# A two-layer streaming encoder on eight cores: five changes of order, and the later weights multiplied in plain fp32

## The chip, the cores and the metric

The kernel runs on the eight cores of one Trainium2 chip, the same program on each with its own rows. The metric is the device time of the slowest core in microseconds. Seven cores take 74 rows each of the 512-row prompt; the eighth takes the 32-row sample with its caches. The cores exchange nothing.

## What is computed

Everything is fp32 and d is 2048. Layer 0 takes h = rmsnorm(x) * (1 + scale) + shift, where shift, scale and gate come from silu(c) @ w_ada + b_ada (the "modulation"). One projection of h feeds differential attention (8 heads; the weights are softmax1 - lambda * softmax2) and latent attention (8 heads over a 512-wide latent plus a 64-wide rotary key). A key is visible if its chunk of 64 frames isn't later than the query's. The heads, normed and gated, go through w_out:

```
o = jnp.concatenate([o_a.reshape(b, s, W_A), o_b.reshape(b, s, W_B)], axis=-1) * jax.nn.silu(gate)
return o @ w_out, new_rows
```

x takes gate * y on top. Layer 1 is a pool mixer:

```
u, gate = jnp.split(h @ w_in, 2, axis=-1)
m = jnp.einsum('bsgc,gcd->bsgd', d, w_grp).reshape(b, s, W_C) * scale
y = (m * jax.nn.silu(gate)) @ w_out
```

d is a trailing mean over 2, 4, 8 or 16 rows, minus u. A last RMSNorm closes it. New keys, values, latents, rotary keys and pool rows are outputs too.

## The kernel before

**Rows and weights.** A core works on M = 89 query rows (74 of its own and a halo of 15) and R = 512 key rows. All weights stream once from HBM, in 439 units of 128 partitions by 1024 fp32 (512 KiB). SyncE alone issues these loads, in the order of the units, into eleven slots `raw`; a load waits until TensorE is done with the unit that had the slot eleven before (`s.before`, L667 to 669).

**Order.** `build_schedule` writes one list of steps, and each engine walks it in order and does its part. Units are steps; between them stand `h`, `modT` (called `expand` in the planner), `turn`, `scores`, `most`, `exp`, `norm`, `weightsT`, `values` and so on. Every engine's queue is thus in the order of this list, and an engine that waits holds back all that comes after.

**Split weights.** For most weights (`SPLIT_KINDS`) ScalarE copies the unit to `w_hi` in fp32r (L996) and VectorE takes the rest, raw minus high, to `w_lo` (L1170). The activation has a high and a low part as well, and TensorE does three fp32r matmuls for each 128 rows of the contraction: high by high, high by low, low by high (L801 to 803). `plan_ahead` puts these splits into the two engines' queues up to LEAD = 8 units early. The output projection (`out`), and in layer 1 `u`, `pg`, `grp` and `pout`, work so too, with M columns of activation as the fixed operand and 512 columns of weights streaming. A unit is two such 128-row blocks. `og`, `h1`, `d` and `y` are the activations; each has a `_hi` and a `_lo`.

**Modulation.** A chunk (`ada`) has eight units in plain fp32. The condition vector stands in one column of a 32-wide fixed operand, and the unit's four pieces of 256 columns go to four column groups of the array at once (L770 to 775). ScalarE copies the bank, then `modT` turns the rows to columns with four small matmuls (L836). There are 24 chunks: 8 for shift and scale of layer 0 come first, 16 are in `late`. Of those one follows at once, ADA_EARLY - 1 = 8 are spread over the projections, and 7 over attention.

**The first stage.** `h(j)` makes four of the sixteen 128-row blocks of h. Between the modulation chunks stand the units `K(0..2, j-1)`, which need them.

**Attention.** Iteration i of a loop over 16 softmaxes (8 differential heads, then 8 latent ones): `scores(i)`, `most(i)` (the maximum, VectorE), `norm(i-1)`, fill, `values(i-3)`, fill, `turned(i-2)` (transposes the weights, which ScalarE copies to `pt`), fill, `exp(i)` (ScalarE). A fill takes small projections, modulation chunks and the first units of `out`. `scores(i)` waits for `exp(i-1)`, whose banks it writes. Latent scores end in a bf16 matmul that adds the mask (L926).

**After attention.** The rest of `out`, sums to x, `norm1`, `h1T` (transposes xn, VectorE and ScalarE make h1), then u and pg of four groups, `pool`, `grp`, `yT`, and `pout`.

The lines of the units that the change names, before it:

```
mm(dst, a_hi[:, at, 0:M], wh[:, ws], k == 0, False)
mm(dst, a_hi[:, at, 0:M], wl[:, ws], False, False)
m = mm(dst, a_lo[:, at, 0:M], wh[:, ws], False, k == n_k - 1)
```

Of the kernel before, what the change touches and what calls it, by code (L numbers as in the profile page):

```python
# [16 lines left out]
P = 128  # L17
# [40 lines left out]
SPLIT_KINDS = ("K", "V", "C", "P", "q", "cq", "gate", "out", "u", "pg", "grp", "pout")  # L58
# [4 lines left out]
ADA_EARLY = 9  # L63
# [45 lines left out]
def build_schedule():  # L109
# [90 lines left out]
    for n_a, a in enumerate(late):  # L200
        chunks.append(chunk_units("ada", a) + ([lambda n_a=n_a: expand(late[n_a - 1])] if n_a else []))
# [8 lines left out]
    for j in range(4):  # L210
        for p in range(8):
# [100 lines left out]
    def values(s):  # L312
# [10 lines left out]
        if values_done[0] == HEADS:  # L323
            later.append(lambda: add("square_o"))
            for a in range(2):
                later.append(lambda a=a: lane("subln", 7, a=a))
                for kind in ("subln_root", "subln_gate", "subln_high", "subln_low"):
                    later.append(lambda a=a, kind=kind: add(kind, a=a))
# [6 lines left out]
    fills = 3 * (len(sm) + 2)  # L335
# [15 lines left out]
    for i in range(len(sm) + 3):  # L351
# [12 lines left out]
        if i > len(sm):  # L364
            take(output, 2)
        if i < len(sm):
            add("exp", soft=sm[i])
# [23 lines left out]
    for j in range(4):  # L391
        if j == 1:
            expand(late[-1])
        first = 0 if j == 3 else 4
        for p in range(first, 8):
# [4 lines left out]
    add("norm1")  # L400
    lane("h1T", 7, j=0)
    lane("h1T", 4, j=1)
    add("h1_low", j=0)

    between = {0: [lambda: add("h1_low", j=1)], 1: [lambda: lane("h1T", 7, j=2)], 2: [lambda: add("h1_low", j=2)],
               3: [lambda: lane("h1T", 4, j=3)], 4: [lambda: add("h1_low", j=3)]}
    grp = []
    for g in range(4):
        for p in range(8):
            unit("u", g, p)  # L410
            if g == 0:
                for go in between.get(p, []):
                    go()
            if p == 2:
# [52 lines left out]
class Tally:  # L467
# [5 lines left out]
    def after(self, ins):  # L473
# [12 lines left out]
          ("given_p", (P, NK)), ("weights", (len(UNITS), P, UNIT)))  # L486
# [5 lines left out]
def program(nc, i, o):  # L492
    keep = ExitStack()
    with keep:
# [57 lines left out]
        og_hi = sb("og_hi", [P, KT, M], F32R, X)  # L552
        og_lo = sb("og_lo", [P, KT, M], F32R, X)
        sb("x_rest", [P, HEADS * NK + KB * HEADS * P - 3 * D - 2 * KT * M], scope=X)
# [21 lines left out]
        h1_hi = sb("h1_hi", [P, KT, M], F32R, H)  # L576
        h1_lo = sb("h1_lo", [P, KT, M], F32R, H)
        u = sb("u", [M + STATE, D], scope=H)
        pg = sb("pg", [M, D], scope=H)
        d_hi = sb("d_hi", [P, KT, M], F32R, H)  # L580
# [1008 lines left out]
```

## Time and profile before

| | us |
|---|---|
| median of 3 runs | 1026.14 (1018.57 to 1101.17) |
| the profiled execution | 1021.39 |
| its span on the slowest core, 6 | 1019.7 |
| the other cores' spans | 999.7 to 1017.1 |
| TensorE busy | 819.4 (80%) |
| VectorE busy | 439.3 (43%) |
| ScalarE busy | 362.6 (36%) |
| HBM read | 244.74 MB, 242 GB/s over the span |

The profile is of one execution. PE is TensorE's matmuls and PEld its weight loads, DVE is VectorE, ACT ScalarE, POOL GpSimd; SPq is SyncE's queue, which issues the weight loads. PEclk is the clock that TensorE was granted, as a share of 2.4 GHz; it has the levels 1.0 and 0.5, and a mean lies between. A plain fp32 matmul leaves two records, an fp32r matmul one. A record lasts from its start to the modelled end of its drain, so the distance between starts is what a matmul costs in a row of them. Times in the rows are us from the span's start. Line L740 is the helper that issues every matmul, and L752 that for transposes, so groups go by the names of the tiles.

### The profile page before, as it was taken

The page shows a single profiled execution, that of the slowest core. Times are in us where ns is not written, and L with a number is a line of the kernel's source. Part 1 is how long each engine was busy: PE and PEld are TensorE (multiplying, and loading weights), DVE is VectorE, ACT ScalarE, POOL GpSimd, SP SyncE. Part 2 cuts the span into 40 slices and gives each one's busy share as a digit, 9 for nine tenths or more (in the row PEclk, how much of TensorE's full clock was granted, in tenths as well). Part 3 has the DMA queues.
Part 4 walks back from the last instruction along what each step waited for, and adds up shares of the span by engine and source line. Part 5 has one row for each costly group of instructions (what it writes and reads, how often), then busy time and mean ns, then how long its engine had stood idle before and what let it go on. Part 6 is the DMA issues. An engine that isn't in the chain of part 4 may idle for free.

```text
span 1019.7 us, 14117 instructions; the slowest of 8 cores (999.7 to 1019.7 us)
## 1 busy us (share of the span) xinstructions
PE 819.4 (80%) x4918; PEld 584.6 (57%) x4918; DVE 439.3 (43%) x560; ACT 362.6 (36%) x510; POOL 24.3 (2%) x49
## 2 busy tenths in 40 slices
PE   0549778799997999999977788687979589998950
PEld 0117556577765677777634665465767356666530
DVE  3241441544343444334133221214337668887860
ACT  3211221233343334233112321212235657776730
POOL 2000000300000000000010000000000000000000
PEclk9969879799998999999986968888979889999985
DMA  8997887898978579689744755404587869999920
GB/s 205 335 323 266 294 293 265 294 282 263 296 268 273 177 265 296 241 271 311 265 131 170 263 168 199 154 18 142 217 268 245 269 196 324 334 333 329 342 102 25
DMA packets 67980, 247.58 MB, mean 243 GB/s; under 512 B 8428, under 2 KB 8504, under 8 KB 66960
## 3 DMA queue, kind: packets, MB, share of 16 engines
q1 hardware_dynamic: 64728, 235.19, 69.6%
q0 software_dynamic: 3184, 11.49, 4.2%
q8 instruction: 41, 0.67, 0.3%
q14 instruction: 27, 0.22, 0.1%
HBM read 244.74 MB, written 1.91 MB: 242 GB/s over the span
## 4 chain that ended last, share of the span: by engine, by line
PE 65%; DMA 13%; ACT 6%; issue 6%; DVE 5%; SPq 1%; DVEq 0%; ACTq 0%
PE banks L740 63%; DMA w_raw<-in_weights 13%; ACT w_hi L996 2%; PE banks L752 2%; DVE w_lo L1170 1%; ACT pd L1082 1%; SPq L669 1%; ACT pm L1086 1%; DVE pd L1333 0%; DVE xT L1221 0%; DVE h_lo L1230 0%; DVE xT L1225 0%; DVE st L1297 0%; ACT L1125 0%; ACT L1086 0%
## 5 line engine op out<-in xcount | busy, mean ns | idle before, releaser
L1170 DVE TENSOR_TENSOR w_lo<-w_raw,w_hi 128x1024 fp32r<-128x1024 f32 x233 | 280.4, 1223 | 243.5 <-ACT w_hi L996 240.8
L996 ACT ACTIVATE w_hi<-w_raw 128x1024 fp32r<-128x1024 f32 x233 | 243.1, 1056 | 256.7 <-DMA w_raw<-in_weights 153.0
L740 PE MATMUL banks<-h_hi,w_hi 128*128 128x512 f32 (+1 forms) x336 | 137.6, 410 | 39.6 <-DVE h_lo L1230 33.6
L740 PE MATMUL banks<-h_lo,w_hi 128*128 128x512 f32 (+1 forms) x336 | 135.1, 402 | 0.0
L740 PE MATMUL banks<-h_hi,w_lo 128*128 128x512 f32 (+1 forms) x336 | 134.5, 400 | 0.0
L740 PE MATMUL banks<-w_raw,cond 128*32 128x256 f32 x1536 | 102.9, 412 | 38.5 <-DMA w_raw<-in_weights 37.8
L740 PE MATMUL banks<-w_hi,h_hi 128*89 128x512 f32 x240 | 98.2, 409 | 8.9 <-DVE h_lo L1393 8.6
L740 PEld LDWEIGHTS banks<-h_hi,w_hi 128*128 128x128 f32 (+1 forms) x336 | 65.0, 194 | 60.1 <-issue 45.2
L740 PEld LDWEIGHTS banks<-w_raw,cond 128*32 128x32 f32 x1536 | 47.2, 115 | 86.0 <-issue 62.4
L740 PE MATMUL banks<-w_hi,h_lo 128*89 128x512 f32 x240 | 96.2, 401 | 0.0
L740 PE MATMUL banks<-w_lo,h_hi 128*89 128x512 f32 x240 | 95.9, 400 | 0.0
L740 PEld LDWEIGHTS banks<-h_hi,w_lo 128*128 128x128 f32 (+1 forms) x336 | 64.7, 193 | 15.4
L740 PEld LDWEIGHTS banks<-h_lo,w_hi 128*128 128x128 f32 (+1 forms) x336 | 65.1, 194 | 14.3
L740 PE MATMUL banks<-ckvT,qlp 128*89 128x272 f32 x128 | 40.7, 472 | 24.1 <-ACT pm L1086 20.7
L740 PEld LDWEIGHTS banks<-w_hi,h_hi 128*89 128x89 f32 x240 | 38.0, 158 | 26.0 <-issue 10.8
L740 PEld LDWEIGHTS banks<-w_hi,h_lo 128*89 128x89 f32 x240 | 37.9, 158 | 19.1 <-issue 1.0
L740 PEld LDWEIGHTS banks<-w_lo,h_hi 128*89 128x89 f32 x240 | 38.1, 159 | 16.4 <-issue 0.6
L740 PEld LDWEIGHTS banks<-ckvT,qlp 128*89 128x89 f32 x128 | 23.7, 194 | 37.3 <-issue 31.9
L1003 ACT ACTIVATE ada_rows<-banks 128x256 f32<-128x256 f32 x24 | 9.0, 375 | 77.1 <-PE banks L740 77.1
L1300 DVE TENSOR_REDUCE st<-banks 89x1 f32<-89x544 f32 x8 | 5.8, 721 | 62.6 <-PE banks L740 62.6
L740 PEld LDWEIGHTS banks<-c_sel,ada_rows 128*128 128x128 f32 x192 | 24.1, 197 | 10.2 <-issue 10.1
L740 PE MATMUL banks<-kT,qT 64*89 64x272 f32 x64 | 13.9, 520 | 17.6 <-ACT pd L1082 16.4
(224 smaller groups left out, 848.1 us busy)
## 6 DMA issues: line engine op xcount, KB each, us to landing
w_raw<-in_weights SPq DMA_DIRECT2D x439, 512.0 KB, 8.6
xT<-in_xT SPq DMA_DIRECT2D x4, 1024.0 KB, 14.0
v_p<-in_given_v POOLq DMA_DIRECT2D x5, 512.0 KB, 22.8
kT<-in_given_k POOLq DMA_DIRECT2D x4, 544.0 KB, 7.2
given_c<-in_given_c POOLq DMA_DIRECT2D x1, 1024.0 KB, 13.2
x<-in_x_rows POOLq DMA_DIRECT2D x1, 712.0 KB, 5.3
scale_b<-in_scale_pool POOLq DMA_DIRECT2D x1, 712.0 KB, 5.9
gfin_b<-in_gfin POOLq DMA_DIRECT2D x1, 712.0 KB, 10.9
```

The source lines that it names most:

```text
L669: sp.dma_start(raw[:, s.slot], i["weights"][s.unit]).then_inc(raw_in[s.slot], 16)
L740: return pe.matmul(out, lhsT, rhs, start=start, stop=stop)
L752: m = pe.transpose(dst[0:width, q * n_rows:(q + 1) * n_rows], src[:, q * width:(q + 1) * width], c["ident"][0:n_rows, 0:n_rows])
L996: act.activation(hi[:, w.high], raw[:, w.slot], ACT.Copy).then_inc(w_upper, 1)
L1003: act.activation(ada_rows[:, s.nth % 2, :], PS[:, s.bank, 0:AW], ACT.Copy).then_inc(row_free[s.bank], 1)
L1082: ins = act.activation(halves(pd[0:M, f.buffer, e, 0:NK]), PS[0:M, 2 * e:2 * e + 2, 0:HALF], ACT.Exp, bias=t[:, 2 + e:3 + e], scale=DIFF_S ...
L1086: act.activation(halves(pm[0:M, f.buffer, 0:NK]), PS[0:M, 0:2, 0:HALF], ACT.Exp, bias=t[:, 2:3], scale=MLA_SCALE, accum_out=t[:, 4:5]).the ...
L1170: dve.tensor_tensor(lo[:, w.slot], raw[:, w.slot], hi[:, w.high].bitcast(F32), ALU.subtract).then_inc(w_lower, 1)
L1300: mine.after(dve.tensor_reduce(t[:, 0:1], PS[0:M, 0:2, 0:HALF], AX.XY, ALU.max))
```

## The change

- Loop over attention: `exp(i)` stands right behind `most(i)`, then fill, `norm(i)`, `turned(i-1)`, fill, `values(i-2)`, fill. It has one iteration less.
- ADA_EARLY goes from 9 to 7, two chunks follow the first stage at once instead of one, six stay in attention, and the last two (of GATE1) stand behind `norm1`.
- `K(0..2, j-1)` stand behind parts 1, 4 and 7 of SHIFT0's chunk.
- The mask of latent attention goes into the unused 64 rows of `kpeT` and `qpeT`, which the loads fill; the bf16 matmul goes.
- `modT` takes two matmuls with both columns of `sel`, instead of four.
- `out`, `u`, `pg`, `grp` and `pout` use the raw weights in plain fp32, with the activation in three column groups of 32, 32 and 25 rows. Their splits, and the low parts of og, h1, d and y, go.

```diff
-SPLIT_KINDS = ("K", "V", "C", "P", "q", "cq", "gate", "out", "u", "pg", "grp", "pout")
+SPLIT_KINDS = ("K", "V", "C", "P", "q", "cq", "gate")
+FULL_KINDS = ("out", "u", "pg", "grp", "pout")
-ADA_EARLY = 9
+ADA_EARLY = 7
-    for n_a, a in enumerate(late):
+    for n_a, a in enumerate(late[:-2]):
...
-            if j and p == 7:
-                unit("K", 0, j - 1)
...
-            if j and p == 3:
-                unit("K", 1, j - 1)
-            if j and p == 7:
-                unit("K", 2, j - 1)
-    for n_g, go in enumerate(chunks.pop()):
-        go()
-        if n_g == 2:
-            expand(SHIFT0[3])
-            add("h", j=3)
+            if j and p in (1, 4, 7):
+                unit("K", p // 3, j - 1)
+    for n_c in range(2):
+        for n_g, go in enumerate(chunks.pop()):
+            go()
+            if n_c == 0 and n_g == 2:
+                expand(SHIFT0[3])
+                add("h", j=3)
...
-    for i in range(len(sm) + 3):
+    for i in range(len(sm) + 2):
         if i < len(sm):
             add("scores", soft=sm[i])
             add("most", soft=sm[i])
-        if 1 <= i < len(sm) + 1:
-            add("norm", soft=sm[i - 1])
+            add("exp", soft=sm[i])
         fill(i)
-        if i >= 3:
-            values(sm[i - 3])
+        if i < len(sm):
+            add("norm", soft=sm[i])
+        if 1 <= i <= len(sm):
+            turned(sm[i - 1])
         fill(i)
-        if 2 <= i < len(sm) + 2:
-            turned(sm[i - 2])
+        if i >= 2:
+            values(sm[i - 2])
         fill(i)
...
-        if i < len(sm):
-            add("exp", soft=sm[i])
...
     add("norm1")
+    for go in chunk_units("ada", late[-2]):
+        go()
     lane("h1T", 7, j=0)
     lane("h1T", 4, j=1)
-    add("h1_low", j=0)
+    expand(late[-2])
+    for go in chunk_units("ada", late[-1]):
+        go()
...
-                    pool.memset(qpeT[DQK:P], 0.0).then_inc(pe_zero, 1)
+                    pool.dma_start(qpeT[DQK:P], i["q_rows"]).then_inc(given_T_in, 16)
...
+            FULL_OF = {"out": og, "u": h1, "pg": h1, "grp": d, "pout": y}
...
-                        ws = slice(kk * COL, (kk + 1) * COL)
-                        dst = PS[0:M, s.bank, :]
-                        mm(dst, a_hi[:, at, 0:M], wh[:, ws], k == 0, False)
-                        mm(dst, a_hi[:, at, 0:M], wl[:, ws], False, False)
-                        m = mm(dst, a_lo[:, at, 0:M], wh[:, ws], False, k == n_k - 1)
+                        for tile in range(-(-M // TW)):
+                            rows = slice(TW * tile, min(TW * tile + TW, M))
+                            m = mm(PS[rows, s.bank, :], act_of[:, at, rows], wr[:, kk * COL:(kk + 1) * COL], k == 0, k == n_k - 1)
...
-                    for q in range(4):
-                        m = mm(PS[:, s.bank, q:q + 1], ada_rows[:, s.nth % 2, q % 2 * P:(q % 2 + 1) * P], c["sel"][:, q // 2:q // 2 + 1], True, True)
+                    for q in range(2):
+                        m = mm(PS[:, s.bank, q:q + 3:2], ada_rows[:, s.nth % 2, q * P:(q + 1) * P], c["sel"][:], True, True)
...
-                            mm(dst, qpeT[:, f.x, :], kpeT[:, keys], False, False)
-                            m = mm(dst, maskq[:, 0:M], maskk[:, keys], False, True)
+                            m = mm(dst, qpeT[:, f.x, :], kpeT[:, keys], False, True)
```

## Rows read from the trace of the kernel before

**Rows 1.** Busy time by stretch: PE, PEld, DVE, ACT, POOL, clock, DMA share, GB/s

```profile
186.00:515.70 329.70, 312.29 (x1781) 232.84 (x1781) 129.48 (x144) 110.45 (x151) 10.08 (x19) 0.97 0.83 264
515.70:755.40 239.70, 187.10 (x1321) 137.80 (x1321) 69.25 (x131) 58.61 (x120) 4.69 (x8) 0.84 0.50 171
755.40:802.90 47.50, 47.45 (x242) 35.62 (x241) 32.11 (x36) 27.34 (x35) 0.00 (x0) 0.96 0.81 272
802.90:815.40 12.50, 1.45 (x9) 1.21 (x9) 5.44 (x11) 6.71 (x12) 1.58 (x3) 0.67 0.67 217
815.40:982.80 167.40, 159.43 (x712) 107.45 (x712) 135.97 (x131) 117.35 (x131) 1.51 (x3) 0.97 0.90 298
860.00:880.00 20.00, 20.00 (x92) 13.73 (x91) 17.99 (x18) 15.66 (x18) 0.00 (x0) 1.00 1.01 333
```

**Rows 2.** The page's DMA issues: count, size of one, us to landing

```profile
w_raw<-in_weights SPq DMA_DIRECT2D x439, 512.0 KB, 8.6
```

**Rows 3.** Timeline of PE in the output projection: start, us, engine, line, instruction

```profile
796.45 0.39 PE L740 MATMUL banks<-w_hi,og_hi 128*89 128x512 f32 x1
796.68 0.39 PE L740 MATMUL banks<-w_lo,og_hi 128*89 128x512 f32 x1
```

**Rows 4.** Timeline of PE: mask of latent scores, modulation chunk, the modT behind

```profile
703.47 0.28 PE L740 MATMUL banks<-maskk,maskq 128*89 128x272 bf16 x1
703.68 3.66 PE L740 MATMUL banks<-w_raw,cond 128*32 128x256 f32 x64
707.27 1.05 PE L740 MATMUL banks<-c_sel,ada_rows 128*128 128x1 f32 x8
```

**Rows 5.** Timeline of PE: plain fp32 latent scores, undivided, and the next group

```profile
721.86 2.00 PE L740 MATMUL banks<-ckvT,qlp 128*89 128x272 f32 x8
723.70 0.62 PE L740 MATMUL banks<-kpeT,qpeT 128*89 128x272 f32 x2
```

**Rows 6.** Groups of instructions by line: count, busy us, mean ns, idle before

```profile
L1170 DVE TENSOR_TENSOR w_lo<-w_raw,w_hi 128x1024 fp32r<-128x1024 f32 x233 | 280.4, 1223 | 243.5 <-ACT w_hi L996 240.8 <-DVE mod L1183 0.7 <-DVE pg L1403 0.5
```

**Rows 7.** Timeline from the last output matmul to the first of u

```profile
802.45 0.40 PE L740 MATMUL banks<-w_hi,og_lo 128*89 128x512 f32 x1
...
808.69 1.44 PE L752 MATMUL banks<-c_ident,pg 89*128 89x89 f32 x8 [5.84 <-ACT pg L1130]
...
811.44 1.22 DVE L1170 TENSOR_TENSOR w_lo<-w_raw,w_hi 128x1024 fp32r<-128x1024 f32 x1 [3.70 <-ACT w_hi L996]
...
815.39 0.70 PE L740 MATMUL banks<-w_hi,h_hi 128*89 128x512 f32 x1 [5.26 <-DVE h_lo L1393]
```

**Rows 8.** Timeline of one latent head, from its maximum to the next scores

```profile
649.82 0.72 DVE L1300 TENSOR_REDUCE st<-banks 89x1 f32<-89x544 f32 x1 [4.59 <-PE banks L740]
...
654.73 2.38 DVE L1333 RECIPROCAL pd<-pd 128x356 f32<-128x356 f32 x1 [0.17 <-DVE mod L1183]
...
659.10 1.28 ACT L1086 ACT_TABLE_LOAD   x1
660.40 0.71 ACT L1086 ACTIVATE pm<-banks,st 89x544 f32<-89x544 f32 x1
...
661.34 1.18 PE L740 MATMUL banks<-ckvT,qlp 128*89 128x272 f32 x2 [6.61 <-ACT pm L1086]
```

**Rows 9.** Waits of PE in 516 to 755: us in total, times, longest

```profile
PE banks L740 <- ACT pm L1086: 20.7, 7, 6.6
PE banks L740 <- ACT pd L1082: 16.4, 7, 4.7
...
PE banks L740 <- DVE rope L1272: 2.9, 1, 2.9
```

**Rows 10.** The chain that ended last, first stage: start, us, what

```profile
111.53 16.75 PE banks L740 x104
...
128.81 9.19 DMA w_raw<-in_weights
...
185.93 51.27 PE banks L740 x216
```

More of the change, by code:

```diff
@@ L326, in values @@
                 later.append(lambda a=a: lane("subln", 7, a=a))
-                for kind in ("subln_root", "subln_gate", "subln_high", "subln_low"):
+                for kind in ("subln_root", "subln_gate", "subln_copy"):
                     later.append(lambda a=a, kind=kind: add(kind, a=a))
@@ L333, in values @@
             later.reverse()
-    fills = 3 * (len(sm) + 2)
+    fills = 3 * (len(sm) + 1)
     ada_even = [len(chunks) / fills, 0.5]
@@ L413, in build_schedule @@
                     go()
+                if p == 2:
+                    expand(late[-1])
             if p == 2:
@@ L485 @@
           ("given_k", (P, HEADS, NK)), ("given_v", (P, KB, HEADS * P)), ("given_c", (P, KB, LORA)), ("given_cT", (P, LT, EXTRA)),
-          ("given_p", (P, NK)), ("weights", (len(UNITS), P, UNIT)))
+          ("given_p", (P, NK)), ("q_rows", (DQK, HEADS, M)), ("weights", (len(UNITS), P, UNIT)))
 OUTS = (("y", (M, D)), ("k", (HEADS, P, M)), ("v", (M, HEADS * P)), ("ckv", (M, LORA)), ("kpe", (DQK, M)), ("pool", (2, STATE, D)))
@@ L754, in turn4 @@
                 return m
-            H_OF = {"q": (h_hi, h_lo), "cq": (h_hi, h_lo), "gate": (h_hi, h_lo), "out": (og_hi, og_lo), "u": (h1_hi, h1_lo),
-                    "pg": (h1_hi, h1_lo), "grp": (d_hi, d_lo), "pout": (y_hi, y_lo)}
+            H_OF = {"q": (h_hi, h_lo), "cq": (h_hi, h_lo), "gate": (h_hi, h_lo)}
+            FULL_OF = {"out": og, "u": h1, "pg": h1, "grp": d, "pout": y}
             for s in STEPS:
@@ L782, in _ @@
                         k = 2 * s.part + kk
+                        ws = slice(kk * COL, (kk + 1) * COL)
+                        dst = PS[0:M, s.bank, :]
+                        mm(dst, a_hi[:, k, 0:M], wh[:, ws], k == 0, False)
+                        mm(dst, a_hi[:, k, 0:M], wl[:, ws], False, False)
+                        m = mm(dst, a_lo[:, k, 0:M], wh[:, ws], False, k == KT - 1)
+                    m.then_inc(unit_done, 1)
+                elif s.kind in FULL_OF:
+                    act_of = FULL_OF[s.kind]
+                    for kk in range(2):
+                        k = 2 * s.part + kk
                         n_k = 4 if s.kind == "grp" else KT
@@ L1108, in _ @@
                     act.activation(rso, rso, ACT.Sqrt).then_inc(so_std, 1)
-                elif s.kind == "subln_high":
+                elif s.kind == "subln_copy":
                     act.wait_ge(o_gated, s.a + 1)
                     act.wait_ge(out_done, 16 * EARLY_STORES)
-                    act.activation(og_hi[:, 4 * s.a:4 * s.a + 4], oT[:, 4 * s.a:4 * s.a + 4], ACT.Copy).then_inc(o_upper, 1)
+                    act.activation(og[:, 4 * s.a:4 * s.a + 4], oT[:, 4 * s.a:4 * s.a + 4], ACT.Copy).then_inc(og_ready, 1)
                 elif s.kind == "uv":
@@ L1130, in _ @@
                             act.activation(xn[:, cs], x[:, cs], ACT.Copy, scale=ss[:, 0, 6:7]).then_inc(xn_ready, 1)
-                elif s.kind == "h1T":
-                    act.wait_ge(h1_full, s.j + 1)
-                    act.activation(h1_hi[:, 4 * s.j:4 * s.j + 4], h1_t[:, s.j % 2], ACT.Copy).then_inc(h1_upper, 1)
                 elif s.kind == "u" and s.last:
@@ L1336, in _ @@
                     dve.tensor_tensor(oT[:, heads], oT[:, heads], gT[:, heads], ALU.mult).then_inc(o_gated, 1)
-                elif s.kind == "subln_low":
-                    heads = slice(4 * s.a, 4 * s.a + 4)
-                    dve.wait_ge(o_upper, s.a + 1)
-                    dve.wait_ge(out_done, 16 * EARLY_STORES)
-                    dve.tensor_tensor(og_lo[:, heads], oT[:, heads], og_hi[:, heads].bitcast(F32), ALU.subtract).then_inc(og_ready, 1)
                 elif s.kind == "uv":
@@ L1470, in tables @@
             "rope": np.stack([np.tile(cos.T, (2, 1)), np.tile(sin.T, (2, 1))], axis=1), "cosq": cos[:M], "sinq": sin[:M],
-            "maskq": maskq, "maskk": maskk, "poolB": pool}
+            "maskq": maskq, "maskk": maskk, "q_rows": np.repeat(maskq[DQK:P, None, :], HEADS, axis=1), "poolB": pool}
 def lay_out(f):
@@ L1577 @@
         own = dict(shared, **tables(core), **rows_of_core(f, core))
+        own["given_p"][DQK:P] = own["maskk"][DQK:P]
         in_maps.append({"in_" + k: np.ascontiguousarray(v) for k, v in own.items()})
```

62 lines of the change are left out of this document (18 added, 44 removed).

## The prediction

> **What bounds the kernel now.** I read the spans first (core 6 is the slowest, 1019.7 us; its execution took 1021.39 us on the clock of the runs, 1.7 us around the span), then the chain of waits, then busy time by stretch. The chain falls into six stages; [rows 1] give those from B on. **A** (to 186.0): modulation and the first K products. **B** (186.0 to 515.7): the projections, PE busy 312.3 of 329.7. **C** (515.7 to 755.4): attention, PE busy only 187.1 of 239.7 at a mean clock of 0.84, DMA at half load. **D** (755.4 to 802.9): the end of attention and 20 units of the output projection, PE never idle. **F** (802.9 to 815.4): the norm, PE nearly idle. **E** (815.4 to 982.8): the pool layer, 104 units. After that comes an unchanged tail of 37 us of norm and stores. In E the engine that sets the pace is the DMA: in its middle 333 GB/s at a share of 1.01 [rows 1], so a unit of 512 KiB [rows 2] takes 524,288 B / 333 GB/s = 1.57 us, and the stage as a whole takes 167.4/104 = 1.61 us a unit. PE is close behind it.
>
> **The change part by part.**
>
> *A unit's price on PE.* Split: six fp32r matmuls that start 0.23 us apart [rows 3], 1.38 us a unit. Unsplit: the only plain fp32 work in column groups is the modulation, where 64 records, eight units of four groups by 256 columns, follow each other until the next group begins 3.59 us on (3.45 without the last one's drain) [rows 4]: 0.431 us for 256 columns with all groups side by side. A new unit streams two times 512 columns, in three groups side by side: 4 x 0.431 = 1.72 us. The undivided form gives nearly the same: 8 records over 272 columns take 1.84 us [rows 5], 0.43 a record of 512 columns, 1.73 a unit. So the unit becomes 0.35 us dearer on PE, and crosses the DMA's 1.57.
>
> A page's rule speaks against that price. The Trainium skill, "TensorE: Matmul & The Clock Gate", Part 3, gives three column groups of 32 over 512 columns a speedup of 2.38, not 3. By it a unit would cost 1.72 x 3/2.38 = 2.17 us, an estimate; [rows 4] show four groups in a long row of units at no such loss, so the sum goes by them.
>
> *E.* 104 units x 1.72 = 179, plus other PE work. Before, PE was busy 159.4 [rows 1], of which 143 were units; of the remaining 16 I take 12 as work and 4 as slow clock at the start. Plus 2 for the wait before the last yT, which stays. 193 against 167.4: **+26**. ACT and DVE lose their 104 high and low parts (DVE 1.22 us each [rows 6]), but PE hides both engines, so this returns nothing.
>
> *D.* PE-bound already: 20 x 0.35 = **+7**.
>
> *F.* Two modulation chunks (16 units) now stand here, and h1 has no high and low part. PE ended at 802.85, transposed at 808.7, and the first u began at 815.4, because h1 sat behind a w_lo [rows 7]. Now h1 is ready near 811, but 16 units lie ahead of u(0,0). Eleven slots: about eleven of them are loaded when D ends, the others and u wait for slots and DMA. PE does the first eight in 3.5 us, the next eight after the second turn and modT near +9, ending near +12.6; u's weights, the 17th unit, land near +12 (6 x 1.57 after the first slots come free, and some 2 us of landing). At the slow clock the second eight take 7 and u starts at +16. Before it was +12.5. **+1**, bounds -1 and +4. DMA, idle a third of this stretch before, is the cover; without it the 16 units cost 25 us.
>
> *C.* Before, exp(i) stands last in its iteration, so ACT does the pt copy of an older head first, and the next scores find nothing else between. [rows 8] show it: the maximum was taken at 649.8, the exp ran at 660.4 (behind transposes, pt, a gate step and a table load), and the scores waited 6.6 us. PE waits of this kind sum to 20.7 + 16.4 us [rows 9]. With exp directly behind the maximum, its 2 to 3.5 us lie beside the fills, turned(i-1) and values(i-2). The engines' own work: a clock of 0.84 between full and half means 32% of the stretch, 77 us, at the lower level; taking half of it as excess, PE's work at the full clock is between 187.1 - 38 = 149 (all of it busy) and 187.1 - 12 = 175 (the 53 idle us all in it). I take 165, as the sequence is dense where the clock is full. Off it: the bf16 mask, 16 matmuls of about 0.21 (703.47 to 703.68 [rows 4]), 3.4; one modulation chunk, 3.45; modT at two matmuls instead of four, 1.05 to 0.55 [rows 4], 4. On it: 12 out units x 0.35, 4. That is 158. On top I keep 25 of idle and slow clock: the first two heads have little to cover exp with (twice 3), the qpeT and rope loads (2.9 before [rows 9]; q_rows adds 0.2 MB to POOL's queue in place of a memset), the sublayer norm's table loads and reciprocals of 2.4 us (8), the rest DMA landings. 183 against 239.7: **-57**, bounds -77 (5 left over) and -20 (the stall stays half as large). Out units no longer need ACT and DVE in this stage, so no exp waits behind a split whose weights haven't landed. 73 units need 115 us of DMA, less than 183.
>
> *B.* Two chunks less of modulation: 16 units x 0.43 = 6.9. modT halves for 6 and goes for 2: 5. Of about 17 us of idle, 3 go with the bursts of eight that emptied the slots: together about **-14**, bounds -8 and -22.
>
> *A.* K(0) moves two units later in the stream, so it reaches PE 2 x 1.6 = 3.1 us later. A later period is a loop: slot free, 9.2 us of load, split, h, PE 16.8 [rows 10]. K(0)'s load now waits for the K(2) before it, 5 us later, but then finds the queue nearly empty: a difference below 1 us a period. The second modulation chunk ahead of K(.,3) takes h(3) out of the way, but adds 8 loads of 1.6 us; K(0,3) begins near 189 instead of 185.9. **+3**, bounds 0 and +8.
>
> Sum: 1021.4 + 3 - 14 - 57 + 7 + 1 + 26 = 987.4. The median of the runs shown, 1026.14, is one that lies 0.5% above this execution, the lowest 0.3% below it; I say **988 us**.
>
> **The rivals.**
>
> 1. *The attention stalls only change their name.* PE then waits for norm, pt or a landing where it waited for exp. For it: after 8 fast modulation units DMA needs 12.6 us to refill, and the norm parts sit in the same two queues. Against: the waits on exp are 37 of the stage's 53 idle us [rows 1, 9]. C gives 25 and B 5: 1021.4 + 3 - 5 - 25 + 7 + 1 + 26 = **1028**. This is also the case in which the reordering doesn't do what it says.
>
> 2. *Slower: the column groups don't run fully side by side over 512 columns*, or PE is held below full clock once it streams fp32 without a pause. Place: all 136 unsplit units. It decides from a unit price of 1.72 + (1041.8 - 987.4)/136 = 2.12 us on. At 2.17 the sum is 987 + 136 x 0.45 = **1048**. Against: the clock reads 1.00 in 860 to 880 with PE busy all 20 us [rows 1], and [rows 4]. The same page, Part 1, has a peak-current limit of 13/16 of the clock once three cores of a die are dense; by it a unit takes 1.72 x 16/13 = 2.12 us, an estimate. This trace, with eight cores dense, grants 1.00 there.
>
> 3. *Unsplit units cost PE no more than the DMA.* The groups share one moving stream and no run of before has three of them. If a unit costs 1.6 or less, E stays at 167 and D gains: 987 - 26 - 4 = **957**. Against: both nearby rows give 1.72.
>
> **How the numbers follow.** Forecast 0.64, rival 1 0.17, rival 2 0.10, rival 3 0.09. The forecast's own range is 968 to 1008: the bounds of C and B, which don't all fall one way. The range that holds 8 in 10 leaves out rival 2 and the far side of 1 and 3: **955 to 1030**. Under 2% nothing is told from no change; against the profiled execution that is 1001 to 1042. Faster: nine tenths of the forecast, rival 3, a little of rival 1: 0.70. Same: the forecast's upper end and most of rival 1: 0.20. Slower: 0.10.
>
> **What would show it.** Records of w_raw with h1 or og that make a unit 1.72 us; E near 193 with PE, not DMA, full and DMA near 0.9; scores that begin without a wait on pd and pm from the third head on; PE idle in C under 25 us and its clock over 0.92; first u about 13 us after the last out; K(0,3) near 189. It is wrong if the unit's price lies over 2 us, or if C stays over 215.

## The result

| | before | after |
|---|---|---|
| median of 16 runs, us | 1023.01 | 1030.07 |
| the profiled execution | 1021.39 | 1030.53 |
| its slowest core's span | 1019.7 | 1029.0 |

The ratio is 1.0077, with a 95% interval of 1.006 to 1.0094. The forecast was 988 us, a ratio of 0.966. The kernel became 0.8% slower, less than the 2% from which the forecast counts a difference; 1030.07 lies at the very edge of the range (955 to 1030), on the wrong side of before. In some executions one die stands at a lower granted clock and takes longer (1122.86 and 1145.92 us for the changed kernel): ratios and stages leave such executions out, and of the profile of experiment 1, where the dies differ by 1%, attention isn't compared.

The stages of the prediction, each as the median over the eight cores of one profiled execution (A ends at the first matmul of K(0,3), B at the first scores, C and D at the last `out` matmul, F at the first u, E at the last `pout`):

| us | A | B | C + D | F | E | tail | span |
|---|---|---|---|---|---|---|---|
| before | 184.3 | 326.8 | 281.8 | 12.7 | 166.8 | 37.4 | 1009.9 |
| after | 204.4 | 319.7 | 245.4 | 21.0 | 195.7 | 37.6 | 1024.2 |
| difference | +20.1 | -7.1 | -36.4 | +8.3 | +28.9 | +0.2 | +14.3 |
| forecast | +3 | -14 | -50 | +1 | +26 | 0 | -34 |
| missed by | 17 | 7 | 14 | 7 | 3 | 0 | 48 |

The parts of a row are medians by themselves, so they add up to the span only within a microsecond.

No single step carries the miss: A has 17 of the 48 us, C + D 14, B and F 7 each. Kernels that share a stage differ in it by some us (A: 204.4 after, 200.9 and 199.1 in experiments 5 and 1; B: 326.8 before, 334.4 in experiment 10), so A and B are read to within 5 to 8 us; E repeats within 2.5. The stages of the slowest core (B, C + D, F, E, and the middle of E), as windows (the stretch, its length, then busy time and instructions of PE, PEld, DVE, ACT and POOL, PE's granted clock, the DMA share and GB/s):

```profile
203.96:526.75 322.79, 302.27 (x1613) 225.46 (x1613) 130.42 (x141) 112.41 (x151) 4.30 (x8) 0.97 0.79 254
526.75:774.52 247.77, 225.52 (x1638) 143.95 (x1641) 60.12 (x127) 51.77 (x120) 4.51 (x8) 0.91 0.59 202
774.52:795.68 21.16, 13.03 (x141) 6.07 (x136) 4.02 (x10) 5.30 (x10) 1.57 (x3) 0.76 1.00 306
795.68:991.38 195.70, 193.81 (x1340) 57.75 (x1340) 11.90 (x19) 14.43 (x28) 1.51 (x3) 0.99 0.83 278
840.00:860.00 20.00, 20.00 (x142) 6.44 (x139) 0.00 (x0) 1.66 (x3) 0.00 (x0) 1.00 0.80 260
```

Against [rows 1]: the pool layer (fourth line, and its middle in the fifth) has PE full and DMA at 0.80, where DMA was at 1.01 before; the bound has changed hands. Attention (second line) has only 22 us of idle time left, but stands at a clock of 0.91. PE's waits over the whole execution (what PE waited for: us, times, longest):

```profile
PE banks L738 <- ACT ada_rows L1007: 42.9, 5, 13.8
...
PE banks L738 <- DVE w_lo L1171: 11.5, 7, 3.4
...
PE banks L738 <- DVE pd L1327: 4.8, 1, 4.8
PE banks L738 <- ACT pd L1086: 4.7, 1, 4.7
...
PE banks L738 <- ACT pm L1090: 1.8, 2, 1.2
```

The waits on ACT's pm and pd, 20.7 and 16.4 us before [rows 9], are down to 1.8 and 4.7, with 4.8 on VectorE's pd beside them. The largest wait is a new one, on the copy of a modulation bank, 42.9 us.

Where it sits is seen in the chain of waits of the first stage (start, us, what):

```profile
80.02 24.30 PE banks L738 x140
104.38 6.16 DMA w_raw<-in_weights
110.62 1.06 ACT w_hi L1000
...
120.65 24.47 PE banks L738 x140
...
187.56 13.63 DMA w_raw<-in_weights
```

and in the timelines of that moment, of ScalarE and PE (start, us, engine, operation, tiles; in brackets the idle time before it and what ended it):

```profile
110.62 1.06 ACT L1000 ACTIVATE w_hi<-w_raw 128x1024 fp32r<-128x1024 f32 x1 [11.43 <-DMA w_raw<-in_weights]
116.67 2.62 ACT L1061 ACTIVATE h_hi<-xT 128x512 fp32r<-128x512 f32 x4 [5.00 <-DVE xT L1226]
119.19 1.04 ACT L1000 ACTIVATE w_hi<-w_raw 128x1024 fp32r<-128x1024 f32 x1
120.14 0.36 ACT L1007 ACTIVATE ada_rows<-banks 128x256 f32<-128x256 f32 x1
120.65 1.93 PE L738 MATMUL banks<-w_raw,cond 128*32 128x256 f32 x16 [12.08 <-ACT ada_rows L1007]
```

PE stands still for 12.1 us in front of the *modulation* chunk that comes before K(0), because ScalarE hasn't copied the previous chunk's bank out. ScalarE's queue holds, in this order, the split of K(0) (`w_hi`; its load landed at 110.6), `h_hi`, the split of K(1), and then `ada_rows`. The kernel before has the same queue at this place:

```profile
102.84 1.06 ACT L996 ACTIVATE w_hi<-w_raw 128x1024 fp32r<-128x1024 f32 x1 [7.83 <-DMA w_raw<-in_weights]
108.89 2.62 ACT L1057 ACTIVATE h_hi<-xT 128x512 fp32r<-128x512 f32 x4 [5.00 <-DVE xT L1225]
111.42 1.04 ACT L996 ACTIVATE w_hi<-w_raw 128x1024 fp32r<-128x1024 f32 x1
112.36 0.36 ACT L1003 ACTIVATE ada_rows<-banks 128x256 f32<-128x256 f32 x1
111.53 0.76 PE L740 MATMUL banks<-h_hi,w_hi 128*128 128x512 f32 x1 [6.72 <-DVE h_lo L1230]
```

There the copy is as late, but nobody waits for it: PE's next step is K(0), which needs only `h`, and K(0) starts at 111.53, before the copy. With K(0) at the third step of the chunk, two units of the chunk (the x16) stand in front of it, and they need the bank. A period grows from 35.4 to 40.0 us. And at 187.6, behind the second chunk that was put after the stage, K(0,3) has its slot and waits another 13.6 us for its load.

### The profile page after: what moved, and what is told of

Read it like the earlier page. It is cut to its first block, busy times and chain, and to the rows that moved or that the text cites. A ratio compares the mean times of both kernels' runs of the same rounds, so it can differ in the third digit from the quotient of the medians.

```text
span 1029.0 us, 14792 instructions; the slowest of 8 cores (1007.3 to 1029.0 us)
## 1 busy us (share of the span) xinstructions
PE 852.8 (83%) x5622; PEld 502.3 (49%) x5622; DVE 272.9 (27%) x406; ACT 224.0 (22%) x370; POOL 24.1 (2%) x49
## 4 chain that ended last, share of the span: by engine, by line
PE 70%; DMA 14%; DVE 4%; ACT 4%; issue 4%; SPq 1%; DVEq 0%; ACTq 0%
PE banks L738 68%; DMA w_raw<-in_weights 14%; PE banks L750 2%; ACT w_hi L1000 1%; DVE w_lo L1171 1%; ACT h_hi L1061 1%; ACT pd L1086 1%; DVE st L1298 1%; DVE pd L1334 0%; SPq L667 0%; DVE xT L1222 0%; DVE xT L1226 0%; DVE st L1301 0%; DVE x L1370 0%; DVE ckv_p L1267 0%
## 5 line engine op out<-in xcount | busy, mean ns | idle before, releaser
L738 PE MATMUL banks<-w_raw,cond 128*32 128x256 f32 x1536 | 112.3, 433 | 84.9 <-DMA w_raw<-in_weights 42.2
L1171 DVE TENSOR_TENSOR w_lo<-w_raw,w_hi 128x1024 fp32r<-128x1024 f32 x97 | 118.1, 1224 | 195.6 <-ACT w_hi L1000 195.1
L1000 ACT ACTIVATE w_hi<-w_raw 128x1024 fp32r<-128x1024 f32 x97 | 102.1, 1058 | 193.1 <-DMA w_raw<-in_weights 128.0
L738 PE MATMUL banks<-w_raw,h 128*32 128x512 f32 (+1 forms) x768 | 115.2, 601 | 1.3 <-ACT u L1136 0.9
L738 PEld LDWEIGHTS banks<-h_hi,w_hi 128*128 128x128 f32 (+1 forms) x336 | 65.1, 194 | 32.5 <-issue 17.4
L738 PEld LDWEIGHTS banks<-h_lo,w_hi 128*128 128x128 f32 (+1 forms) x336 | 65.1, 194 | 14.4
L738 PEld LDWEIGHTS banks<-w_raw,h 128*32 128x32 f32 (+1 forms) x768 | 29.1, 109 | 75.6 <-issue 74.4
L738 PE MATMUL banks<-w_raw,og 128*32 128x512 f32 (+1 forms) x384 | 58.0, 595 | 0.0
L738 PE MATMUL banks<-w_raw,y 128*32 128x512 f32 (+1 forms) x384 | 55.1, 592 | 0.0
L738 PE MATMUL banks<-w_hi,h_hi 128*89 128x512 f32 x112 | 46.0, 410 | 0.0
L738 PE MATMUL banks<-w_lo,h_hi 128*89 128x512 f32 x112 | 44.8, 400 | 0.0
L738 PE MATMUL banks<-w_hi,h_lo 128*89 128x512 f32 x112 | 44.8, 400 | 0.0
L738 PE MATMUL banks<-pt,ckv_p 128*128 128x178 f32 x160 | 27.7, 335 | 4.8 <-DVE pd L1327 4.8
## 6 DMA issues: line engine op xcount, KB each, us to landing
v_p<-in_given_v POOLq DMA_DIRECT2D x5, 512.0 KB, 31.8
kT<-in_given_k POOLq DMA_DIRECT2D x4, 544.0 KB, 14.4
```

Source lines behind the costliest of these rows:

```text
L738: return pe.matmul(out, lhsT, rhs, start=start, stop=stop)
L1000: act.activation(hi[:, w.high], raw[:, w.slot], ACT.Copy).then_inc(w_upper, 1)
L1171: dve.tensor_tensor(lo[:, w.slot], raw[:, w.slot], hi[:, w.high].bitcast(F32), ALU.subtract).then_inc(w_lower, 1)
```

## The experiments

All ratios are to the kernel before, run on the same chip. Experiments 1 to 4, 5 to 8 and 9 to 12 ran on one chip each, where the kernel before had medians of 1027.8, 1020.9 and 1026.4 us, so kernels of different groups are compared by ratio. "..." marks where a diff is cut. Periods are from one first K(0) to the next, medians of the cores.

**1. The order alone.** The kernel after with its weights split as before; everything else of the change is in.

```diff
-SPLIT_KINDS = ("K", "V", "C", "P", "q", "cq", "gate")
-FULL_KINDS = ("out", "u", "pg", "grp", "pout")
+SPLIT_KINDS = ("K", "V", "C", "P", "q", "cq", "gate", "out", "u", "pg", "grp", "pout")
...
```

> The changes of order, the mask in the key rows and the two-matmul modT, with every weight still split. Theory P (the unsplit units cost what their PE time says, 1.72 against 1.38 us, and that is what eats the gain of the order): the pool stage falls back from 196 to about 167 us, the output projection's 32 units from 1.72 to 1.38, the first stage keeps its 18 us of loss; in all about 990 us, ratio 0.97. Rival S (the unsplit weights freed ScalarE and VectorE in attention, and without that the exp is late again): attention and output projection give 25 instead of 50 us, about 1015 us, ratio 0.99.

Measured: 998.17 us, ratio 0.9732 (0.9695 to 0.9769). A is 199.1, its period 38.8, F 23.9: the two losses of the order are there without the unsplit weights, and E is back at 168.5. That is 8 us over the 990 of the first theory and well under the 1015 of its rival.

**2. Unsplit weights alone**, in the order of before.

```diff
-SPLIT_KINDS = ("K", "V", "C", "P", "q", "cq", "gate", "out", "u", "pg", "grp", "pout")
+SPLIT_KINDS = ("K", "V", "C", "P", "q", "cq", "gate")
+FULL_KINDS = ("out", "u", "pg", "grp", "pout")
...
```

> The order of before, mask matmul and four-matmul modT as before; only out, u, pg, grp and pout unsplit in three column groups. Theory P: 104 units that were paced by the DMA at 1.61 now by PE at 1.72 plus other PE work, +26 to +29; 32 output units +0.34 each, +11; minus some 5 for h1 and exp that no longer sit behind splits: about 1055 us, ratio 1.03. Rival S: the freed engines give attention 15 us or more, about 1038 us, ratio 1.015.

Measured: 1053.79 us, ratio 1.0251 (1.0202 to 1.03). E +28.0, F -4.2, C + D only +1.4, B +6.0. The 32 units of C and D cost nothing here: PE's idle time in the stage falls from 50 to 41 us, which is about the 11 us that they add, and its waits on pm and pd from 37.1 to 27.6. So the product of the two parts, 0.9732 x 1.0251 = 0.998, is 1% better than both together.

**3. K units back at their old places** in the kernel after.

```diff
+            if j and p == 7:
+                unit("K", 0, j - 1)
...
-            if j and p in (1, 4, 7):
-                unit("K", p // 3, j - 1)
+            if j and p == 3:
+                unit("K", 1, j - 1)
+            if j and p == 7:
+                unit("K", 2, j - 1)
```

> The changed kernel with the units K(0..2, j-1) back at their old places; everything else stays. Theory L (first stage: the new place puts the load of K(0) behind the K(2) before it, and ScalarE waits for that load ahead of h and ahead of the copy of the modulation rows, so PE stands still before the next modulation chunk): periods fall from 40.5 back to 35.3 us, about 1014 us, 0.985 of the changed kernel. Rival C (the second modulation chunk ahead of K(.,3) is what costs): 1027 us, periods unchanged or the time returned in the next stage.

Measured: 1023.3 us, ratio 0.9959 (0.994 to 0.9979), 1.2% under the kernel after. A falls by 16.1 us to 188.3, its period to 35.3. The chain of waits shows the old loop again:

```profile
75.76 16.41 PE banks L742 x100
...
92.70 9.39 DMA w_raw<-in_weights
...
110.88 27.93 PE banks L742 x200
```

Against the 204.4 of the kernel after, the old places give back 16 us of the 20; against the 199.1 and 200.9 of the two other kernels with its first stage, 11 and 13. The expectation was a whole of 0.985 of the changed kernel, or 0.997 by the rival; it is 0.988, as B came out 3.1 us longer. What is left of A's loss lies in the last period, which is 42.2 against 39.0 before.

**4. The splits seven units early instead of eight**, in the kernel after. One unit less was to put `h` in front of K(0)'s split.

```diff
-LEAD = 8
+LEAD = 7
```

> The changed kernel with LEAD = 7: the split of K(0) then stands behind h in the queues of ScalarE and VectorE, since the unit is exactly eight ahead; all other splits also come one unit later. Theory L: h no longer waits for a load, the periods of the first stage fall to 32 us or less, bounded by 19 units of 1.6 us; about 1008 us. Rival D (the loop of slot and load alone sets the period, the split's place is nothing): 1028 to 1032 us.

Measured: 1029.26 us, ratio 0.9998 (0.9973 to 1.0023). A is 193.5, 11 us less, its period 37.8, half way. The wait on `ada_rows` falls only from 41.9 to 36.7 us in the stage. ScalarE's timeline says why: `h_hi` now comes first (106.94 to 109.56) and K(0)'s split behind it, but then stands K(1)'s split, which waits for its own load until 114.18, and only then `ada_rows`, at 115.14. K(1) is exactly seven units ahead of the copy, so its split still goes first. The theory that freeing `h` brings the periods to 32 is refuted, and so is its rival, by which the place of the split is nothing: the whole is at the rival's 1028 to 1032, but A is 11 us shorter.

**5. Undivided fp32**, in the kernel after: one matmul with 89 columns of activation instead of three groups.

```diff
-                        for tile in range(-(-M // TW)):
-                            rows = slice(TW * tile, min(TW * tile + TW, M))
-                            m = mm(PS[rows, s.bank, :], act_of[:, at, rows], wr[:, kk * COL:(kk + 1) * COL], k == 0, k == n_k - 1)
+                        m = mm(PS[0:M, s.bank, :], act_of[:, at, 0:M], wr[:, kk * COL:(kk + 1) * COL], k == 0, k == n_k - 1)
```

> The changed kernel with each unsplit block as one matmul over all 89 columns instead of three column groups. Theory U (a plain fp32 record of 512 columns takes 0.43 us either way): unit 1.72 to 1.73 us, within 0.3% of the changed kernel's time. Rival V (the column groups hide weight loads that an undivided matmul shows): unit 1.8 us or more, 10 us slower.

Measured: 1033.21 us, ratio 1.0111 (1.0072 to 1.015); after was at 1.0077, so the whole can't be told apart. The stage can: E is 191.8 against 195.7. PE's timeline of the kernel after:

```profile
842.76 1.11 PE L738 MATMUL banks<-c_ident,mod 128*89 128x128 f32 x8
843.80 10.49 PE L738 MATMUL banks<-w_raw,h 128*32 128x512 f32 x72
854.23 1.13 PE L738 MATMUL banks<-pool_b,u 104*128 104x89 f32 x8
855.28 8.78 PE L738 MATMUL banks<-w_raw,h 128*32 128x512 f32 x60
...
936.61 53.84 PE L738 MATMUL banks<-w_raw,y 128*32 128x512 f32 x375
```

and of this one:

```profile
847.09 1.04 PE L738 MATMUL banks<-c_ident,mod 128*89 128x128 f32 x8
847.97 10.46 PE L738 MATMUL banks<-w_raw,h 128*89 128x512 f32 x24
858.26 1.02 PE L738 MATMUL banks<-pool_b,u 104*128 104x89 f32 x8
859.12 8.75 PE L738 MATMUL banks<-w_raw,h 128*89 128x512 f32 x20
```

A unit has 12 records in three groups and 4 undivided. 72 records and 24 records are both six units, in 10.49 and 10.46 us: without the last drain, 0.18, that is 1.72 and 1.71 a unit. Dividing gives and takes nothing there. The difference lies between the rows: from the start of the eight `mod` matmuls to the first of the unit it is 1.04 us divided and 0.88 undivided, from the unit's start to `pool_b` 10.43 and 10.29, over `pool_b` 1.05 and 0.86. Each change from the divided form to the full one or back costs 0.14 to 0.19 us; the stage has 30 of them, and it is 3.9 us shorter. The Trainium skill, "TensorEngine Tiling (Array Packing)", Key Properties, says that changing the tiling mode drains the engine; these rows agree.

**6. The loop of attention, the mask and the two-matmul `modT` alone.** Chunks and K units stay where they were, weights stay split.

```diff
...
-        if 1 <= i < len(sm) + 1:
-            add("norm", soft=sm[i - 1])
+            add("exp", soft=sm[i])
...
```

> The kernel before with only the attention loop's order, the mask in the key rows and the two-matmul modT; places of K, number and places of modulation chunks, and split weights as before. Theory A (the attention loop is the whole gain; the moves of K and of the chunks only lose): attention and output 237 instead of 282 us, the first two stages together 508 to 511, norm gap 12.7, pool stage 167: some 45 us less than before, ratio 0.956. Rival M (the moved chunks carry part of the gain, since attention holds 24 units less of them): attention and output 250 or more, ratio 0.97.

Measured: 960.69 us, ratio 0.9395 (0.9355 to 0.9435), the best so far and better than both theories. C + D takes 223.5, 58.3 less than before; A, B, F and E are within 2 us. The whole gain of the change is in this part.

**7. The same, and the last two chunks behind `norm1`**, so that five of the seven stay in attention.

```diff
-    for n_a, a in enumerate(late):
+    for n_a, a in enumerate(late[:-2]):
...
+    for go in chunk_units("ada", late[-2]):
+        go()
...
```

> As y1_attention_only, with the last two modulation chunks behind norm1 as in the changed kernel. Theory F (the gap of the norm is too short for 16 loads: 25 us of DMA against 12.7 us, of which up to eleven units are loaded before): gap from 12.7 to 23 or 24 us, attention 7 us shorter, in all 3 to 5 us slower than y1. Rival G (the chunks lie in idle time, and it was the unsplit weights that lengthened the gap): gap under 15 us, 5 us faster than y1.

Measured: 980.33 us, ratio 0.959 (0.955 to 0.963): 20 us slower than 6, with exactly the same work. F is 24.1, 11 more. But C + D, which lost two chunks, 7 us of work, is 235.2, 12 *longer*. The first line is the whole stretch of attention and its `out` units on core 2, the next two a part of the first heads:

```profile
502.55:738.75 236.20, 211.44 (x1376) 160.71 (x1376) 99.13 (x163) 82.64 (x151) 4.52 (x8) 0.89 0.61 192
532.00:547.00 15.00, 11.18 (x58) 9.22 (x55) 6.86 (x14) 5.11 (x14) 0.54 (x1) 0.58 0.04 11
547.00:562.00 15.00, 15.00 (x108) 12.76 (x110) 1.73 (x3) 2.80 (x9) 0.00 (x0) 0.62 0.38 113
```

The same of experiment 6:

```profile
504.78:726.53 221.75, 204.66 (x1512) 151.90 (x1512) 101.95 (x167) 84.84 (x155) 4.52 (x8) 0.95 0.77 243
535.00:550.00 15.00, 13.27 (x136) 9.59 (x137) 5.66 (x13) 5.01 (x15) 0.54 (x1) 0.89 0.75 230
```

Here PE works 11.2 of 15 us at a clock of 0.58 and DMA moves 11 GB/s; the next 15 us are all busy, still at 0.62. In experiment 6 the same stretch has a chunk, and a clock of 0.89. A clock of 0.89 over 236 us is 52 us at the lower level, a clock of 0.95 over 222 is 22; the 30 us of difference lose half their length, 15 us, and PE's idle time rises from 17.1 to 24.8, where the chunks were worth 7. Three of the eight cores kept 0.93 and took 224.6 to 225.0. They are idle 24 us as well, so the 7 us of work came back as idle time, and even they gained nothing by giving it away.

What differs is where the chunks fall. The first rows are of experiment 6, the last two of this one, both on core 2, behind the same matmuls on `qpe`:

```profile
536.78 0.47 PE L876 MATMUL banks<-c_ident,qpe 89*64 89x89 f32 x4 [1.24 <-DVE rope L1269]
537.18 5.35 PE L739 MATMUL banks<-w_raw,cond 128*32 128x256 f32 x64
542.92 1.33 PE L739 MATMUL banks<-pt,v_p 128*128 128x89 f32 x10
...
533.97 0.47 PE L883 MATMUL banks<-c_ident,qpe 89*64 89x89 f32 x4 [1.81 <-DVE rope L1276]
535.96 2.41 PE L746 MATMUL banks<-pt,v_p 128*128 128x89 f32 x10 [1.52 <-ACT qpeT L1069]
```

`fill` spreads the chunks evenly over all fills, so their number moves each of them. With seven, the second comes 30 to 34 us into the stage, on every core; with five it comes at 51 to 59, and the heads between stand without.

**8. Experiment 6 with K(0..2)'s splits five units early in the first stage.**

```diff
-        while splits < len(SPLITS) and SPLITS[splits].unit <= s.last_unit + LEAD:
+        while splits < len(SPLITS) and SPLITS[splits].unit <= s.last_unit + (
+                5 if SPLITS[splits].kind == "K" and SPLITS[splits].chunk < 3 and SPLITS[splits].part < 3 else LEAD):
```

> As y1_attention_only, with the splits of K(0..2, 0..2) put into the queues five units early instead of eight, so that h(j) stands ahead of the split of K(0) in ScalarE and VectorE. Theory L (in the first stage h waits for a load that it doesn't need): the three periods fall from 35.3 us towards 31, bounded by 19 loads of 1.6 us; 8 to 12 us faster than y1. Rival D (slots and loads set the period): under 3 us.

Measured: 952.26 us, ratio 0.932 (0.9274 to 0.9367), the fastest kernel of the study, 7% under before and 7.5% under after. The first K(0) comes at 68.7 instead of 73.9, but the periods stay at 35, where the theory had 31. The chain of the first stage no longer goes through a load between the first three K(0):

```profile
68.76 26.19 PE banks L740 x168
...
103.11 1.15 DVE w_lo L1168
...
104.49 25.41 PE banks L740 x168
```

PE's 26 us are followed by 9 us in which VectorE makes `h` and then K(0)'s `w_lo`, and that comes to the same as the slot, load, split and `h` of before. Two loops of nearly the same length lie beside each other here, and taking the load out of one only shows the other.

**9. Experiment 6 and unsplit weights.**

```diff
-SPLIT_KINDS = ("K", "V", "C", "P", "q", "cq", "gate", "out", "u", "pg", "grp", "pout")
+SPLIT_KINDS = ("K", "V", "C", "P", "q", "cq", "gate")
+FULL_KINDS = ("out", "u", "pg", "grp", "pout")
...
```

> y1_attention_only with out, u, pg, grp and pout unsplit in three column groups: the changed kernel without its moves of K and of modulation chunks. Theory P (PE's price of a unit is all that the unsplit form costs): pool stage 195 instead of 167.6, attention and output +11 for 32 units, gap of the norm 8.5: ratio to the kernel before 0.975. Rival N (fewer splits give attention something back): attention and output within 4 us of y1's 223.5, ratio 0.968.

Measured: 1008.1 us, ratio 0.9815 (0.9783 to 0.9848). Unsplitting costs 4.2% of before here (0.9815 against 0.9395), 43 us, and 26 us in experiment 2. The stages against 6: E +27, F -4, B +9 and C + D +19.7 (243.2 against 223.5). On core 2 attention reads

```profile
518.03:759.48 241.45, 219.38 (x1704) 137.45 (x1704) 60.22 (x127) 51.97 (x121) 4.54 (x8) 0.96 0.66 226
```

and PE waits 3.9 us on VectorE's pd and 2.3 on ScalarE's pm, where experiment 6 has 0 and 0.6.

The clock is that of 6. PE is busy 14.7 us more and idle 5.0 more: 32 units x 0.34 = 10.8, the two waits 5.6, and about 2 for the switches of form (experiment 5 is 2.3 shorter than after in C + D). 1 us is left over. B's +9 is mostly clock (0.93 to 0.95 on these cores, 0.97 to 0.98 in 6; core 6, with 0.98 in both, has 325.8 and 325.3), which none of the edits touches.

**10. The loop alone**, without mask and `modT`.

```diff
-    for i in range(len(sm) + 3):
+    for i in range(len(sm) + 2):
```

> The kernel before with the attention loop's order alone: mask as a bf16 matmul of its own, modT with four matmuls. Theory A (the order is nearly all; mask 3.4 us and modT 0.5 us for each of seven chunks, both on a full PE): attention and output 230 to 231 us, 7 us more than y1, ratio 0.947. Rival B (the small edits fall into waits): within 2 us of y1.

Measured: ratio 0.9474 (0.9427 to 0.952); from 972.51 and 974.84 us. C + D is 229.7, so mask and `modT` are worth 6.2 us there; I had put them at 3.4 + 4.

**11. Experiment 7 with ADA_EARLY = 7**, which moves two chunks out of the projections, so that attention has seven again.

```diff
-ADA_EARLY = 9
+ADA_EARLY = 7
```

> y2_attention_late with ADA_EARLY = 7, so that attention holds seven modulation chunks again, as in y1, and the projections two fewer. Theory K (chunks in attention fill PE's waits and keep its clock full, which is why y2 with five chunks was slower there than y1 with seven): attention and output back from 235 to 224 to 227 us, the clock there from 0.90 to 0.94 or more. Rival W (something else about y2, such as the expansion's place, makes attention slower): stays at 235 or grows with the added work.

Measured: 969.99 us, ratio 0.9428 (0.939 to 0.9465). C + D is back at 222.6, at a clock of 0.94 to 0.96, with two chunks more than in 7, the second of them again 30 to 34 us into the stage. B is 320.0, F 23.8.

**12. Experiment 8 with ADA_EARLY = 7**: nine chunks in attention.

```diff
-ADA_EARLY = 9
+ADA_EARLY = 7
```

> y3_attention_kfirst with ADA_EARLY = 7: nine chunks in attention, six in the projections. Theory K: projections 7 to 10 us shorter, attention less than 7 us longer, as the chunks still fill waits: 0 to 5 us faster than y3. Rival X (attention's PE is full at seven chunks): projections -7, attention +8, no gain.

Measured: 972.73 us, ratio 0.9464 (0.9429 to 0.9499). That is 1.4% of before more than experiment 8, 15 us, and outside both theories. B doesn't gain (325.1), and C + D is 245.5, 22 longer for 7 us of work. Core 0:

```profile
506.07:751.26 245.19, 225.36 (x1648) 166.62 (x1648) 102.41 (x171) 86.26 (x157) 4.52 (x8) 0.91 0.73 256
536.00:551.00 15.00, 11.89 (x59) 10.08 (x59) 6.27 (x14) 5.33 (x14) 0.54 (x1) 0.55 0.51 186
551.00:566.00 15.00, 15.00 (x121) 11.64 (x121) 0.60 (x2) 1.26 (x4) 0.00 (x0) 0.65 0.59 196
```

The same two cold pieces in the first heads as with five chunks. So the reading "the more fill, the better the clock" doesn't hold. Five, seven and nine chunks give 235, 223 and 245, and the trace shows one thing that goes with it: with nine, the second chunk comes at 20 to 22 us and the third at 44 to 53, so again none stands 30 us into the stage, where the second of seven does. The kernel after, with six, has its second at 42 to 45 and a clock of 0.91. No run moved that one chunk alone, so its place is the likeliest cause of the cold pieces and not a shown one. And the clock is not all of it: core 1 has 0.94 here and in experiment 8, and yet takes 241.3 against 222.7 us, with PE busy 13 us more and idle 5 more, for 7 us of work. What the rest of that is stays open.

## Why the prediction was wrong, step by step

**A, forecast +3, measured +20: the step that failed most.** The loop was counted from K(0) to K(0) as slot free, load, split, h, PE, with a difference "below 1 us a period"; the period grew by 4.6 us. The first period of the slowest cores, 35.1 before and 40.6 after, shows which terms were wrong. From the start of K(0) to its next load: 17.7 and 22.5, so 4.8 longer, as forecast (5). From there to the split: 8.7 and 6.2; the queue was emptier, but gave back 2.5, where more than 4 was needed. From the split to K(0): 8.7 and 11.9, where the sum had no difference at all. These 3.2 us are the split of K(1), the copy `ada_rows` and the two chunk units that now stand between `h` and K(0): the forecast took K(0) as the next thing that PE wants, and it was the chunk. The first K(0) itself came 7.3 us later (74.3 to 81.6), where "2 x 1.6 = 3.1" was said. Experiment 3 shows the places of K to be worth 11 to 16 us: K(0,3) came at 204.4 where "near 189" was said, and comes at 188.3 with the old places. The other 4 remain there, 3 of them in the last period; the second chunk behind the stage is the likeliest cause, which no run took alone.

**B, forecast -14, measured -7: the term of the idle time was wrong.** On cores at the same clock (after's core 6 and before's core 4, 0.97 and 0.98) PE is busy 301.2 against 311.2 us, 10 less where I had 12. Idle time was to fall by 3 and grew by 3.8; on cores 2, 4 and 6 it is 14.4, 14.5 and 17.4 before and 20.5, 19.6 and 18.3 after. The part of it that changed is PE's wait for `w_lo`, VectorE's half of a split: 2.9, 2.9 and 5.7 us before on these cores, 8.1, 6.2 and 6.3 after, 9.6, 7.4 and 8.4 in experiment 3. So the new places of K aren't its cause, as experiment 3 has the old ones; the second chunk behind the stage stands in both. The given values' loads land later as well, a median of 31.8 us after their issue against 22.8 before, 31.3 in experiment 3 and 23.9 in experiment 6: in every kernel of this study the late landings go with that second chunk. Whether they hold the splits up was not tried, so the cause of this term stays open.

**C + D, forecast -50, measured -36.** The mechanism was right, and its size: alone (experiment 6) the order gives -58.3; my terms for that kernel, C's 57 and the 4 of its unsplit `out` units, less the 3.5 of the chunk that stays, come to 57.5. The idle time fell to what was forecast (22 of "under 25"). Two other terms of the sum failed. Unsplitting was 4 + 7 = 11 us; measured beside a dense attention it is 19.7, as PE then feels the waits and switches too (experiment 9). And taking a chunk out was -3.5; it gave +2 (245.4 against 243.2 in 9, less than the cores differ among themselves), so at least its gain isn't there. Experiment 7 says how such a number comes about: the work comes back as idle time, and the clock of the first heads costs more than a chunk's work. Of my checks, the clock "over 0.92" missed narrowly (0.91 on the slowest core); "if C stays over 215" didn't come about, as 245.4 less a D of some 54, an estimate (47.5 + 7), leaves 191.

**D, forecast +7.** It ends inside C + D, and no window of its own was read for it.

**F, forecast +1, measured +8.3.** The cover was called "DMA, idle a third of this stretch before", and I had about eleven of the sixteen loads done when D ends. The timeline after, and what the weight queue (q1) and GpSimd's (q0) moved between the end of D and the landing of u's weights at 795.33 (packets, MB, share of the stretch):

```profile
774.72 3.62 PE L738 MATMUL banks<-w_raw,cond 128*32 128x256 f32 x62
...
783.78 4.49 PE L738 MATMUL banks<-w_raw,cond 128*32 128x256 f32 x40
791.76 0.65 PE L738 MATMUL banks<-w_raw,cond 128*32 128x256 f32 x8 [3.49 <-DMA w_raw<-in_weights]
...
q1 hardware_dynamic: 1463, 5.33, 79.5%
q0 software_dynamic: 208, 1.00, 20.3%
```

Thirteen units are done by 788.3; the fourteenth, fifteenth and sixteenth come one by one as they land, the seventeenth is u at 795.68. With unsplit weights and without the chunks F is 8.5 (experiments 2 and 9), with them 21.0: the sixteen units cost 12.5 us, half of their 25. The step that failed is the landing of the first u, which I had at +12 after D and which came at +20.8. Eleven slots aren't eleven loaded units: by the landing times, six of the sixteen had landed when D ended (six or seven on every core), four were on their way, and the eleventh was issued at 774.99. So eleven loads lay ahead of u and not six: the weight queue moved 5.33 MB in the stretch, 10.2 units, and 11 x 1.57 is 17.3 us instead of 9.4. The forecast also left out what GpSimd's queue loads there, the pool state, `pool_b` and `scale_b`, 1.00 MB: 20.3% of the 20.8 us, another 4.2. The two give 21.5. DMA was no spare cover but full, at a share of 1.00 over the stretch.

**E, forecast +26, measured +28.9: the mechanism was right, the size 3 us short.** The price of a unit was forecast at 1.72 us, and 375 records of a row that runs without a pause take 53.84, which is 1.72 for 12. The missing 3 us are the switches between divided and full matmuls, which the sum didn't contain (3.9 by experiment 5). PE is full, as said; DMA is at 0.83 where "near 0.9" was said.

**The rivals.** Rival 1 gave 1028, near the 1030 measured, but by luck: it wanted the waits on exp to change their name, and PE's idle time in C + D fell from 50 to 22 us. Rival 2 (a unit of 2.12 us or more) is refuted by the 1.72. By the Trainium skill, "TensorE: Matmul & The Clock Gate", Part 3, a unit would have been at 2.17, an estimate; the rows measure 1.72 for three groups and 1.71 for the full form. The Trainium skill, "TensorE: Matmul & The Clock Gate", Part 1, has the limit of 13/16 for dense dies; the clock in 840 to 860 was granted at 1.00 with all eight cores at this work. Rival 3 is refuted by E. None of the cases with a chance held what happened, losses in A, B, C and F together: each had bounds, and the sum took values inside them. A was at +8 at most and F at +4.

## What to carry to other kernels

When a unit of work is moved in a list, look at what comes to stand in front of it and what *that* needs; a result that was late in both kernels, and harmless while nobody wanted it, can become the stall, at a step that wasn't moved. A ring of slots isn't a store of loaded units: count the loads that have landed, and every queue that loads in the same stretch. Work that fills the gaps between short dependent steps isn't worth its own duration: taking two chunks out made the stage 12 us longer, adding two 22, through idle time and a clock that fell in the first heads; so the amount and place of fill are tried, not summed. A price measured in a stage with stalls (experiment 2: nothing for 32 dearer units) isn't the price once the stalls are gone (experiment 9: 20 us).

## What was new about the hardware

- On PE, a change between matmuls in 32-column groups and full-width ones costs 0.14 to 0.19 us each time (1.04 against 0.88, 1.05 against 0.86, 10.43 against 10.29).
- In plain fp32, a set of three groups (32, 32 and 25 columns) and one matmul of 89 columns take the same time over 512 columns: 1.72 and 1.71 us a unit, 0.86 us for each block of 128 rows.
- A gap of PE in short dependent steps (11.2 busy of 15 us, clock 0.58) was followed by 15 us without any gap that still ran at 0.62. Over attention such stretches made 235 to 236 us on five cores against 225 on three, for the same program in the same execution, with PE idle 24 to 25 us on all of them.
